# Latent tokens kept column by column, shorter neighbourhood heads, and modulation blocks moved to other stages, in a two-layer diffusion block

### What is the reference?

```python
sh1, sc1, g1, sh2, sc2, g2 = split(cond @ w_mod[l] + b_mod[l], 6)     # likewise for the context
u = rms_norm(h, norm1_g[l]) * (1 + sc1) + sh1
y = concat(neighbourhood, conv, gqa, differential)(u @ w_in[l])
h = h + g1 * (y @ w_out[l])
u = rms_norm(h, norm2_g[l]) * (1 + sc2) + sh2
h = h + g2 * expert_choice_ffn(u)       # 16 experts, each takes its top 64 latent and top 32 context tokens
# neighbourhood: a query of column j sees, in all 8 rows, the 16 columns from
col_start = clip(j - 8, 0, 64 - 16)
col_valid = (j2 >= col_start) & (j2 < col_start + 16)
bias = where(col_valid, rpb[head, row2 - row + 7, j2 - j + 15], -inf)   # plus all 256 context keys, unbiased
# conv: GLU, 31 taps along the token index (row by row), LayerNorm, swish, pointwise
# expert choice: aff = softmax(h @ w_router); gate, idx = top_k(aff of each expert)
```

### What was edited?

The host now hands over the latent tokens, the rotary tables, the bias and the mask in the order of the columns (column 0 with its 8 rows, then column 1), and puts the output back. 128 queries are then 16 columns, and their neighbourhood heads need 32 or 48 columns: 256 latent keys for the first and last tile of queries and 384 for the two between, of 512. Conv still works row by row, so its input and output are reordered by strided access; the token numbers of the top-k are turned back to those of the column order by three small VectorE operations that come after the ranking.

Besides, modulation blocks 8 to 12 run within the attention of the context queries, 13 and 14 in the second norm, 15 to 20 while VectorE ranks, and 21 to 23 after the gather has been issued. Expert loads of layer 0 from the third on wait until the first gather has landed, and their slots come in another order. The first two tiles of the output projection both do six of their eight steps before the wait for the differential heads' norm. In layer 1 the second half of each gather's transposes comes earlier in the expert pair, and the scatter product waits for half of its rows first. Not shown: the same key counts in the operations that follow the scores, reordering in conv and rank, and the host's permutations.

```diff
@@ -60,10 +60,16 @@
 SMALL_N = _at
 
 
+NA_COLS = ((0, 32), (0, 48), (16, 48), (32, 32))
+NA_KEYS = [(ROWS * c0, ROWS * cn) for c0, cn in NA_COLS]
+NA_TABLE = (0, 256, 256, 640)
+MASK_N = 112
+
+
 CONST = {}
 _at = 0
 for _name, _n in (("ident", P), ("ones_d", P), ("ones_c", P), ("ones_h", P), ("swap32", P), ("swap16", P),
-                  ("mask", GRID_W), ("eps", 1), ("pick", 4)):
+                  ("mask", MASK_N), ("eps", 1), ("pick", 4)):
     CONST[_name] = (_at, _at + _n)
     _at += _n
 CONST_N = _at
...
@@ -253,13 +260,11 @@
         MOD_C = MOD_BLOCKS
         STREAM = [("mod", m) for m in range(4)] + [("in", 0, 0)] + [("mod", m) for m in (4, 5)]
         STREAM += [("in", 0, 1)] + [("mod", m) for m in (6, 7)] + [("in", 0, b) for b in (2, 3, 4)]
-        STREAM += [("mod", m) for m in range(8, MOD_BLOCKS)]
-
-        STREAM += [("bias", 0)] + [("mod", MOD_C + m) for m in range(4)]
-        STREAM += [("out", 0, 0), ("out", 0, 1)] + [("mod", m) for m in range(MOD_C + 4, 2 * MOD_BLOCKS)]
+        STREAM += [("bias", 0)] + [("mod", m) for m in range(8, 13)]
+        STREAM += [("out", 0, 0), ("out", 0, 1)] + [("mod", m) for m in range(13, 2 * MOD_BLOCKS)]
         STREAMS = [STREAM, [("in", 1, b) for b in range(IN_BLOCKS)] + [("bias", 1)] + [("out", 1, b) for b in range(OUT_BLOCKS)]]
-        EXP_SLOTS = ((4, 5, 3, 0, 6, 7, 2, 1) * 10 + (4, 5, 3, 0, 6, 2, 1) * 2 + (4, 5), (0, 4, 5, 2, 3, 1, 8, 6, 7))
-        SLOTS = [[0, 1, 2, 3] * 4 + [0, 1] + [2, 3, 0, 2, 3, 0, 2, 1, 4, 5, 3, 0, 2, 1], [0, 2, 3, 1, 0, 2, 3, 1]]
+        EXP_SLOTS = ((2, 3, 6, 7, 1, 4, 5, 0) * 10 + (2, 3, 6, 1, 4, 5, 0) * 2 + (2, 3), (0, 4, 5, 2, 3, 1, 8, 6, 7))
+        SLOTS = [[0, 1, 2, 3] * 3 + [0, 1, 2, 3, 0, 2, 3, 0, 2, 3, 1, 4, 5, 0, 2, 3, 1, 4, 5, 0], [0, 2, 3, 1, 0, 2, 3, 1]]
 
         at, n_at = {}, 0
         for l in range(LAYERS):
...
@@ -311,7 +316,7 @@
             P_STEPS += [v] + [("rope", i) for i in ropes]
 
 
-        MOD_N, MOD_R = range(MOD_C + 4, MOD_C + 6), range(MOD_C + 6, 2 * MOD_BLOCKS)
+        MOD_N, MOD_R, MOD_G = range(13, 15), range(15, 21), range(21, 2 * MOD_BLOCKS)
...
@@ -344,6 +349,22 @@
 
         class Attention:
             pass
+
+        def key_tiles(pair):
+
+            kind, _, where, t = pair
+            if where == "ctx":
+                return [4, 5]
+            if kind == "N":
+                k0, kn = NA_KEYS[t]
+                return [*range(k0 // P, (k0 + kn) // P), 4, 5]
+            return list(range(6))
+
+        def keys(pair):
+            return P * len(key_tiles(pair))
+
+        def quad_tiles(at_l, q):
+            return key_tiles(at_l.pairs[at_l.heads[at_l.quads[q][0]][0]])
 
         A, totals = [], dict(pairs=0, units=0, recs=0, heads=0, fills=0, by_act=0, by_dve=0, quads=0, own=0, lat=0)
...
@@ -441,6 +461,9 @@
                         fill(at[key], a["w_out"][l, key[2]])
                 for j in range(12 * PAIRS):
                     s = slot_of[at["exp", l] + j]
+                    if l == 0 and j == 2:
+
+                        sp.wait_ge(sig["e_g", 0], 32)
                     if s == 8 and j < 9:
 
                         sp.wait_ge(sig["n2_pre", l], since("n2_pre", l) + KD)
...
@@ -641,18 +664,16 @@
 
                 pe.wait_ge(sig["hn_root", l], since("hn_root", l) + 3)
                 pe.wait_ge(sig["v_ev", l], since("v_ev", l) + nv)
-                if l == 0:
-                    modulation(range(8, MOD_BLOCKS))
                 pe.wait_ge(sig["rp_add", l], since("rp_add", l) + 7)
                 if l == 0:
-                    pe.wait_ge(sig["mod_ev"], MOD_BLOCKS)
+                    pe.wait_ge(sig["mod_ev"], MOD_LATE[0])
 
                 at_l, s, s0 = A[l], at_sem, A[l].base
                 steps = [(p - 0.57, "scores", p) for p in range(len(at_l.pairs))]
                 steps += [(fill_at(f) + 2.54, "turn", i) for i, f in enumerate(at_l.fills)]
                 steps += [(pair_at(q) + 4.8, "values", q) for q in range(len(at_l.quads))]
                 if l == 0:
-                    steps += [(32.3 + 3 * x, "mod", x) for x in range(4)] + [(33.3 + 3 * x, "pick", x) for x in range(4)]
+                    steps += [(32.3 + 2.5 * x, "mod", x) for x in range(5)] + [(33.3 + 2.5 * x, "pick", x) for x in range(5)]
                 for _, what, i in sorted(steps):
                     if what == "scores":
...
@@ -661,7 +682,10 @@
 
                             pe.wait_ge(s["s_max"], s0["units"] + 2 * i)
                         q0 = P * t if where == "lat" else LAT + P * t
-                        if where == "lat":
+                        if where == "lat" and kind == "N":
+                            k0, kn = NA_KEYS[t]
+                            cuts = [(0, LAT, TOK, LAT), (1, k0, k0 + kn, 2 * LAT), (0, k0, k0 + kn, 0), (1, LAT, TOK, TOK)]
+                        elif where == "lat":
                             cuts = [(0, LAT, TOK, LAT), (1, CTX, TOK, 2 * LAT), (0, 0, LAT, 0), (1, 0, CTX, TOK)]
                         else:
                             cuts = [(0, LAT, TOK, 0), (1, LAT, TOK, 512)]
...
@@ -724,19 +748,24 @@
                     mm.then_inc(sig["dn_mm", l], 1)
 
                 pe.wait_ge(sig["c_y", l], since("c_y", l) + 1)
+                def out_products(i, ks):
+                    for k in ks:
+                        for t0, n, c in wp:
+                            mm = pe.matmul(ps[:, 4 + 2 * (i % 2) + c, 0:n], w[:, k, P * (i % 4):P * (i % 4) + P],
+                                           u[:, k, t0:t0 + n], start=k == 0, stop=k == KD - 1)
+                    return mm
+
                 for i in range(KD):
                     blk, ct = i // 4, i % 4
                     if ct == 0:
                         w = ready(at["out", l, blk])
+                    if i == 0:
+                        out_products(0, range(6))
+                        out_products(1, range(6))
+                        pe.wait_ge(sig["dn_done", l], since("dn_done", l) + 2)
                     if i >= 2:
                         pe.wait_ge(sig["o_ev", l], since("o_ev", l) + i - 1)
-                    for k in range(KD):
-                        if i == 0 and k == 6:
-
-                            pe.wait_ge(sig["dn_done", l], since("dn_done", l) + 2)
-                        for t0, n, c in wp:
-                            mm = pe.matmul(ps[:, 4 + 2 * (i % 2) + c, 0:n], w[:, k, P * ct:P * ct + P],
-                                           u[:, k, t0:t0 + n], start=k == 0, stop=k == KD - 1)
+                    mm = out_products(i, range(6 if i < 2 else 0, KD))
                     mm.then_inc(sig["o_mm", l], 1)
                     pay()
...
@@ -806,9 +835,16 @@
                 for x in range(4 if both else 2):
                     mm = pe.transpose(ps[:, 3, tk * x:tk * x + tk], rk[0:tk, x, :], cst("ident", tk)[:, 0:tk])
                 mm.then_inc(sig["r_ptr", l], 1)
-
                 pe.wait_ge(sig["ut_ev", l], since("ut_ev", l) + 2 * nt)
-                pe.wait_ge(sig["mod_ev"], 2 * MOD_BLOCKS)
+                if both:
+
+                    for m in MOD_G:
+                        mod_products(m, 6 + m % 2)
+                        if m > MOD_G[0]:
+                            mod_pick(m - 1, 4, MOD_TOK["out"][(m - 1) % 2], 8 * (m - 1 - MOD_G[0]))
+                    pay()
+                    mod_pick(MOD_G[-1], 4, MOD_TOK["out"][MOD_G[-1] % 2], 8 * (MOD_G[-1] - MOD_G[0]))
...
@@ -939,19 +976,23 @@
                                         pe.wait_ge(sig["e_acc", l], (pp * 2 + half_p) * 8)
                                     if pair + 1 < PAIRS:
                                         gather(1 - buf, pair + 1, range(2))
+                                if dn == 3 and pair + 1 < PAIRS and not both:
+                                    gather(1 - buf, pair + 1, range(2, 4))
                                 if both and pair + 1 == PAIRS:
                                     for n in FILLS_AT[dn - 1]:
                                         y_fill(n)
-                        if pair + 1 < PAIRS:
+                        if pair + 1 < PAIRS and both:
                             gather(1 - buf, pair + 1, range(2, 4))
                         while held:
                             release(held.pop(0))
                         if both:
                             continue
                         pe.wait_ge(sig["e_s", l], pp * 2 + half_p + 1)
-                        pe.wait_ge(sig["e_y", l], pp * (2 * DN) + DN * half_p + DN)
+                        pe.wait_ge(sig["e_y", l], DN * pair + DN // 2)
                         pe.wait_ge(sig["e_xev", l], min(pair + 2, PAIRS) * 4)
                         for dt in range(KD):
+                            if dt == KD // 2:
+                                pe.wait_ge(sig["e_y", l], DN * pair + DN)
 
                             pe.wait_ge(sig["e_acc", l], pp * 16 + half_p * 8 + max(dt - 1, 0))
...
@@ -1089,7 +1130,11 @@
```

(96 more changed lines are left out.)

35 lines of the change are left out of this document (20 added, 15 removed).

### Where does the old version spend its time?

How to read it: one execution, slowest core, us unless ns; L and a number is a source line. 1 busy time by engine, 2 the same in 40 slices (tenths; PEclk the granted TensorE clock), 3 DMA queues, 4 the chain that set the end, 5 groups by cost and what they waited for, 6 DMA issues and landing times.

```text
span 2169.0 us, 40965 instructions
## 1 busy us (share of the span) xinstructions
PE 1967.1 (91%) x18300; PEld 1229.6 (57%) x18300; DVE 699.4 (32%) x1324; ACT 518.2 (24%) x1122; POOL 341.7 (16%) x194
## 2 busy tenths in 40 slices
PE   6999979989969999999999899989895899998896
PEld 4656647755536555665555556557642666655553
DVE  3084467853430000000001525367725011111113
ACT  3001226650221111211121311236612111110112
POOL 0000037850000110011100005037800000000000
PEclk9999989999979999999999999989998899999999
DMA  9431140043398999999998211110035799999994
GB/s 398 174 129 39 39 189 1 2 144 144 139 374 342 388 392 394 390 395 382 387 359 327 102 61 73 39 40 2 1 155 198 323 427 426 427 426 427 427 426 180
DMA packets 43739, 525.45 MB, mean 242 GB/s; under 512 B 5232, under 2 KB 5232, under 8 KB 13488
## 3 DMA queue, kind: packets, MB, share of 16 engines
q1 hardware_dynamic: 35136, 492.19, 55.5%
q0 software_dynamic: 6992, 25.43, 3.7%
q10 hardware_dynamic: 1440, 5.24, 0.6%
HBM read 506.85 MB, written 15.99 MB: 241 GB/s over the span
## 4 chain that ended last, share of the span: by engine, by line
PE 70%; DMA 11%; DVE 7%; issue 4%; ACT 3%; PEld 3%; POOL 2%; ACTq 0%; SPq 0%; DVEq 0%; PEldq 0%; POOLq 0%
PE ps L845 14%; PE ps L553 11%; PE ps L839 9%; PE ps L851 7%; PE ps L738 6%; PE ps L673 4%; PE ps L571 4%; DMA ring<-in_w_exp 3%; PE ps L707 3%; PE ps L957 2%; PE ps L691 2%; POOL arena L1675 2%; DMA u<-in_w_exp 2%; PE ps L493 2%; DMA arena<-in_w_exp 2%
## 5 line engine op out<-in xcount | busy, mean ns | idle before, releaser
L553 PE MATMUL ps<-u,ring 128*128 128x512 f32 (+1 forms) x800 | 276.9, 507 | 0.0
L1675 POOL TENSOR_SCALAR arena<-arena,rsum 128x768 f32<-128x768 f32 (+1 forms) x120 | 232.0, 1949 | 182.3 <-DVE rsum L1485 142.0
L553 PEld LDWEIGHTS ps<-u,ring 128*128 128x128 f32 x800 | 151.7, 190 | 123.7 <-issue 115.6
L1602 DVE SCALAR_TENSOR_TENSOR arena<-arena,ps 128x512 f32<-128x512 f32 x40 | 27.4, 685 | 555.8 <-ACT arena L1176 555.8
L845 PE MATMUL ps<-ring,arena 128*32 128x256 f32 x3072 | 171.3, 379 | 0.7 <-ACT arena L1184 0.6
L839 PE MATMUL ps<-ring,arena 128*64 128x256 f32 x1408 | 160.2, 384 | 12.7 <-DMA ring<-in_w_exp 6.3
L1102 ACT ACTIVATE arena<-arena,negmax 128x768 f32<-128x768 f32 (+1 forms) x160 | 135.0, 844 | 127.9 <-DVE arena L1465 101.7
L839 PE MATMUL ps<-arena 128*64 128x256 f32 x1344 | 150.6, 380 | 13.3 <-DMA arena<-in_w_exp 9.6
L673 PE MATMUL ps<-arena 64*128 64x256 f32 (+3 forms) x576 | 120.0, 532 | 31.4 <-DVE arena L1465 21.5
L738 PE MATMUL ps<-u,ring 128*128 128x512 f32 (+1 forms) x384 | 141.2, 530 | 6.6 <-DVE u L1501 6.6
L845 PE MATMUL ps<-arena 128*32 128x256 f32 x2432 | 141.3, 388 | 5.5 <-ACT arena L1158 5.5
(11 more groups left out here) (197 smaller groups left out, 2343.1 us busy)
## 6 DMA issues: line engine op xcount, KB each, us to landing
ring<-in_w_exp SPq DMA_DIRECT2D x92, 2048.0 KB, 16.7
arena<-in_w_exp SPq DMA_DIRECT2D x80, 2048.0 KB, 17.3
ring<-in_w_mod SPq DMA_DIRECT2D x22, 2048.0 KB, 11.6
u<-in_w_exp SPq DMA_DIRECT2D x20, 2048.0 KB, 17.9
ring<-in_w_in SPq DMA_DIRECT2D x10, 2048.0 KB, 11.7
ring<-in_w_out SPq DMA_DIRECT2D x4, 2048.0 KB, 8.4
u_rows<-arena ACTq DMA_DIRECT2D x10, 512.0 KB, 2.9
arena<-in_w_mod SPq DMA_DIRECT2D x2, 2048.0 KB, 18.1
```

The source lines that it names most:

```text
L553: mm = pe.matmul(ps[:, bb, 0:n], w[:, k, P * ct:P * ct + P], u[:, k, t0:t0 + n], start=k == 0, stop=k == KD - 1)
L1675: pool.tensor_scalar(e0, e0, rsum[:, c0:c0 + 1], None, ALU.mult).then_inc(s["p_norm"], 1)
```

### What were the times without the change?

| stretch | what it is | TensorE | VectorE | GpSimd | clock | DMA share |
|---|---|---|---|---|---|---|
| 271 to 325 | layer 0: rotary ends, blocks 8 to 11, attention begins | 38.80 of 54 | 33.73 | 18.82 | 0.84 | 0.46 |
| 325 to 470 | layer 0: attention | 136.31 of 145 | 105.92 | 107.66 | 0.99 | 0.12 |
| 560 to 650 | layer 0: norm, router, rank, first gather | 65.00 of 90 | 39.09 | 4.37 | 0.85 | 0.73 |
| 760 to 1265 | layer 0: experts | 488.66 of 505 | 58.31 | 49.57 | 0.99 | 0.86 |
| 1405 to 1550 | layer 1: rotary ends, attention | 129.80 of 145 | 106.81 | 86.36 | 0.93 | 0.04 |
| 1610 to 2169 | layer 1: router, gather, experts | 477.16 of 559 | 117.15 | 8.36 | 0.96 | 0.86 |

### Did it help?

The kernel now needs 1.6% less time.

The changed kernel takes 2131.76 us, the median of four runs (2129.35 to 2135.05), against 2165.73 us (2160.51 to 2173.89) for the kernel before, run beside it. The ratio is 0.9838, with a 95% interval of 0.9813 to 0.9864: 34 to 35 us faster. The profiled executions have spans of 2133.2 and 2169.0 us, 35.8 us apart.

The account below looks back on a forecast made before the run. TensorE was taken to bound both attention stages, the DMA's 427 GB/s layer 1's experts. Terms: 13 - 3 + 18 + 6 + 2 - 1 = 35 us saved, giving 2130 us, between 2112 and 2150.

Parts of the forecast that it names:

- Modulation blocks out of the way of layer 0's attention: Ahead of layer 0's attention: 20.9 us from first of blocks 8 to 11 to first scores, against 7.4 in layer 1; saves 13 us.
- the slow side: Strided access and GpSimd's mask hold up VectorE, layer 0's experts wait for weights in every pair; ends near 2180 us; slower 0.04.
- One block more inside attention: Layer 0's attention: one more modulation block there gives back about 3 us, by the 3.59 us of a block.
- Shorter heads: Attention, both layers: fewer transposes save about 3.5 us, value products 3, scores some 3; 9 us a layer, 18 in all.
- Filling the output projection's wait: Output projection: filling the wait saves the time TensorE stands still there, 3 us in each layer.
- A shorter first gather: Layer 0's gather of 14.28 us: blocks 21 to 23 fit under it, held-back expert loads may shorten it; 2 us.
- Work inside layer 1's experts: Layer 1's experts run at the DMA's 427 GB/s; work saved inside is mostly lost, an earlier begin moves the end equally.

### Why was the prediction right, and where its terms were not?

The forecast was 2130 us (2112 to 2150), faster; measured were 2131.76 us, 0.9838 of before (0.9813 to 0.9864). **The main cause is that three stretches became shorter: the one from the end of the rotary embedding to the third pair of heads in layer 0's attention by 16.2 us, the output projection with the norm behind it by 3.3 us in layer 0 and 6.7 us in layer 1, and the rest of attention by 3.3 us in layer 0 (with one modulation block more in it) and 7.8 us in layer 1.** These are differences of the two profiled executions; they sum to 37.3 us, of which the other stretches give back 1.5, and 35.8 us are left between the spans. The forecast had 13 us for the first, 6 us for the second, 6 and 9 us for the third, and 1 us to be won elsewhere.

The column order alone took 2151.75 us against 2167.53 (0.9921, 0.9894 to 0.9947), and filling the wait in the output projection alone took 2152.68 us (0.9923, 0.9896 to 0.9949). Both also show 3.6 us in place of 9.5 between the first two pairs of heads, for the reason told in the first point below, so their savings overlap. No run moved the modulation blocks alone.

Term by term:

- **Modulation blocks out of the way of layer 0's attention, forecast 13 us.** Right in the main: from the end of rotary to the first scores 11.3 us became 2.4. But the forecast read the whole stretch of 20.9 us from the first block to the first scores that its chain of work shows, which are those of the second pair, as the price of the blocks, and 5.9 us of it had another cause. GpSimd's pass over the bias began at 294.75 us and lasted 7.73 us, and VectorE's 128x16 operation that makes the second norm's gain, begun 0.04 us later, took 7.72 us. In the kernel with only the output projection filled this operation came 0.05 us ahead of the pass; it took 0.17 us, and the second pair of heads followed the first after 3.6 us instead of 9.5, with all blocks still in place. The prediction saw this 7.73 us and used it as a reason for the slow side; it was a cost that the change removed, since the pass now runs under the convolution and the gain operation behind the output projection. Moved alone, that operation left 2164.48 us against 2167.65, a ratio of 0.9984 (0.9966 to 1.0002): in the medians it is worth 3.2 us, less than in the profiled execution of before, and its interval just includes no gain at all.
- **One block more inside attention, forecast as a cost of 3 us.** About right: from the third pair on 168.65 us with the shorter heads alone, 172.07 and 170.53 us in two kernels with the block, so 1.9 to 3.4 us.
- **Shorter heads, forecast 9 us a layer.** Somewhat too high: 5 to 7 us in layer 0 and 6 to 8 in layer 1, against the kernels with full heads. The reason given was incomplete. The forecast added TensorE's saved busy time, taking it as the bound because it was busy 136 of 145 us. With all of that work put back on TensorE alone, 15.4 us of busy time in layer 1, attention rose by 2.9 us there and by 4.6 to 6.1 in layer 0. More than half of layer 1's gain, and at most a third of layer 0's, therefore stays when TensorE works as much as before. The sum came near because two errors met: TensorE's busy time fell by more than the 9 us added up (the scores of layer 1 alone from 94.9 to 87.5 us, where some 3 us had been put), while not every saved microsecond counts.
- **Filling the output projection's wait, forecast 3 us a layer.** The term most undersized. Alone it gave 5.5 to 6.7 us in layer 1. The wait there is 3.55 us, but behind it the clock was 0.87 on the mean of the next 21 us; with the wait filled it was 1.00. The forecast counted the idle time and not what runs slower after it. In layer 0 the kernels give 3.3 to 6.9 us. There the clock behind the wait was 1.00 in the kernel before, and the product ahead of the projection ran slower in some kernels than in others, with the fill and without, so how much is the fill's stays open.
- **A shorter first gather, forecast 2 us.** Wrong: its part for the context tokens took 14.3 us from issue to landing before and 15.9 us in the changed kernel, and from the router to the first gathered tokens 53.1 us became 54.6. Without the wait that holds the expert loads back these were 15.7 and 54.4 us, and the time was 2128.67 us. The modulation blocks under the gather cost nothing visible, but the hold brings nothing.
- **Work inside layer 1's experts, forecast as mostly lost.** Right: from the first gathered tokens to the end 482.6 us became 481.8, in eight kernels it lay between 481.8 and 483.6, and both kernels move 427 GB/s there. All that came earlier ahead of these experts reached the end in full: 35.0 us where they begin, 35.8 at the end.
- **The slow side (experts that wait for weights, strided access that holds up VectorE).** It did not come: from layer 0's first gathered tokens to layer 1's first scores 792.1 us became 792.6, and rotary in layer 0 ended at 284.1 us instead of 283.6, both within the scatter between kernels of the same code.

So the total was right partly by luck, because errors met: too little for the output projections and for the held operation, too much for the shorter heads and the gather.

### What carries over to other kernels?

A wait that TensorE can be given work for is worth more than its length when the clock falls behind it, as in layer 1 here: read the granted clock of the stretch behind it before sizing the term. A tiny operation with a duration of microseconds is a sign of something that holds it; look for the operation of another engine that ends with it, and move the one that is easier to move. And a high busy share does not make an engine the bound: put back its work alone and see what returns.

### What did the runs show of the hardware?

VectorE and GpSimd held each other up, and which of the two paid followed from the order in which they began. GpSimd's pass of 7.73 us held a VectorE operation with both operands in SBUF for its whole length when the pass was 0.04 us ahead, and not at all when the operation was 0.05 us ahead. Minima that read PSUM ran inside the pass at 0.96 us. When the pass was moved into the convolution it took 26.45 us, while VectorE's products with two SBUF operands there stayed at 1.04 us each: then GpSimd paid. Those products ran back to back until 178.85 us, and the pass, begun at 160.01 us, ended 7.61 us after the last of them, about its usual length. So it did not get on at all while they ran. In the changed kernel, which runs the pass there in four pieces, the first piece took 21.08 us in layer 0 and the three others about 1.74 each. The Trainium skill states this rule on the page "SBUF — State Buffer", section "Who interferes with whom": a VectorE instruction with two SBUF inputs contends with a GpSimd instruction that reads SBUF, and "Issue order, not op shape, decides who blocks." The observations here agree with it; the minima, with their input in PSUM, are not such instructions.

In the kernel with the column order alone the pass stands where it was before, but is cut into four pieces of about 1.7 us, 6.83 us in all; beside it the gain operation took 1.62 us instead of 7.72. Here a shorter piece held it for a shorter time.
